# A transformer block in float32 on one core: the last chunk's down projection by seven products, and the gate's operand in half-token pieces

### Which function is being tuned?

```python
h = h + concat(oA, oB) @ w_out
z = rmsnorm(h, mlp_norm_g) @ w_up              # (1024, 4096)
h = h + square(relu(z)) @ w_down               # (4096, 1024)
gate = sigmoid(rmsnorm(h, ple_norm_g) @ w_ple_gate)   # (1024, 1024)
h = h + gate * (p @ w_ple_proj)
return rmsnorm(h, final_norm_g)
```

### What does the change do?

The last chunk's down projection is made by the seven products too, and `last_tile` and `residual` go. The gate's operand and the squares are made in sixteen pieces of one feature tile and one token half, in the order in which `gather` makes them final (`PIECES`): ScalarE makes `z_hi` and the square, VectorE `z_lo`, GpSimd the sum of squares. The pieces stand in four groups of four between the last weight blocks on ScalarE and GpSimd. The squares go through a buffer of two half tiles. The first gate block is made by token halves, the second half first. At the first chunk ("the sibling's"), the weight sum `s_sum` is made earlier on VectorE, the next one there too and no longer on GpSimd, the waits for the operand's sums and rests are finer, and the mean of squares is taken earlier. PSUM banks and counts of semaphores are moved to fit.

```diff
-GATE0 = MLP0 + 7 * LAST_STAGE + 4
+GATE0 = MLP0 + 14 * CHUNKS
...
+DN0 = 32 * (CHUNKS - 1)
+PIECES = [(e, 1, DN0 + 13 + e) for e in range(4)] + [(4 + i, 1, DN0 + 18 + 2 * i) for i in range(4)]
+PIECES += [(4 + i, 0, DN0 + 25 + i) for i in range(4)] + [(e, 0, DN0 + 29 + e) for e in range(4)]
...
+        acc_g = at("acc_g", [P, T], F32, a_z + 42 * KB_)
+        sq_g = at("sq_g", [P, T], F32, a_z + 46 * KB_)
...
-            return bank((0, 4, 2)[t % 3], 2)
+            return bank((2, 4, 0)[t % 3], 2)
...
-        T_BANK = {T1: 0, T2: 1, T3: 4, T4: 5}
+        T_BANK = {T1: 0, T3: 1, T2: 4, T4: 5}
...
+            sp.wait_ge(s_pool, 4 * CHUNKS)
+            sp.wait_ge(s_dve, 4 * CHUNKS)
+            load(GATE0, 0, wgate_v[:, :, 0:P], wait=False)
+            sp.wait_ge(lo_done, product(CHUNKS - 1, 4) + 1)
+            load(GATE0 + 1, 1, wgate_v[:, :, P:2 * P], wait=False)
...
                 elif j == DT - 2:
                     raw_lo(MLP0, slot[0])
-                else:
-                    sum_s2(0)
+                if j == DT - 1:
                     raw_lo(MLP0 + 1, s_sum[:, :])
...
+            def add_pieces(q):
+                for n in range(4 * q, 4 * q + 4):
+                    a = acc_g[:, half_of(PIECES[n][1])]
+                    pool.wait_ge(sq_t, 2 * DT + n + 1)
+                    pool.wait_ge(sq_ok, 2 * DT + 2 + n)
+                    nc.gpsimd.tensor_tensor(a, a, sq_g[:, half_of(n % 2)], ALU.add).then_inc(sq_ok, 1)
...
                 raw_lo(product(c, 3), s_sum[:, :])
                 raw_lo(product(c, 4), slot[1])
                 raw_lo(product(c, 5), a22[:, :])
+                if c == CHUNKS - 1:
+                    add_pieces(0)
                 raw_lo(product(c, 6), a12[:, :])
-            def add_tile(e):
-                pool.wait_ge(sq_t, 2 * DT + e + 1)
-                pool.wait_ge(sq_ok, 2 * DT + 2 + e)
-                nc.gpsimd.tensor_tensor(acc[:, :], acc[:, :], sqt[:, :], ALU.add).then_inc(sq_ok, 1)
-            nc.gpsimd.memset(acc[:, :], 0.0).then_inc(sq_ok, 1)
-            for n in range(4):
-                raw_lo(product(CHUNKS - 1, n), slot[n % 2])
-                if n:
-                    add_tile(2 * n - 2)
-                    add_tile(2 * n - 1)
             for s in range(2):
+                add_pieces(1 + s)
                 raw_lo(GATE0 + s, slot[s])
-                add_tile(DT - 2 + s)
+            add_pieces(3)
...
                 elif n == DT - 2:
                     act.wait_ge(raw_full[0], raw_count(0))
                     first_hi(MLP0, slot[0])
-                elif n == DT - 1:
-                    act.wait_ge(s_dve, 1)
-                    first_hi(MLP0 + 1, s_sum[:, :])
                 if n % 2 == 0 and n:
                     for m in range(1, 4):
                         t_piece(n // 2 - 1, m)
...
                 else:
                     gained_piece(B22, j - 4, j, 1).then_inc(b22_hi, 1)
                 square_half(DT + n)
+                if n == DT - 2:
+                    act.wait_ge(s_dve, 1)
+                    first_hi(MLP0 + 1, s_sum[:, :])
                 if n % 2 == 0:
                     t_piece(j, 0)
-            for m in range(1, 4):
+            t_piece(3, 1)
+            act.wait_ge(s_pool, 1)
+            raw_hi(MLP0 + 2, slot[0])
+            for m in range(2, 4):
                 t_piece(3, m)
...
+            def gate_pieces(q):
+                for n in range(4 * q, 4 * q + 4):
+                    e, r, final = PIECES[n]
+                    o = slice(e * T + r * HALF, e * T + (r + 1) * HALF)
+                    act.wait_ge(dn_free, final)
+                    nc.scalar.activation(z_hi[:, o], h[:, o], ACT.Copy, scale=g_col[:, 16 + e:17 + e]).then_inc(act_hi, 1)
+                    if n >= 2:
+                        act.wait_ge(sq_ok, 2 * DT + 1 + n)
+                    nc.scalar.activation(sq_g[:, half_of(n % 2)], h[:, o], ACT.Square).then_inc(sq_t, 1)
...
-                sum_hi(up_product(c, 2), slot[0], s_pool, 2 * g + 1)
+                if c:
+                    sum_hi(up_product(c, 2), slot[0], s_pool, 2 * g + 1)
...
                 sum_hi(product(c, 5), raw_x[a22][:, :], raw_x_full[a22], 32 * (g + 1))
                 round_down(c, 6, z_sq, 4 * c + 4)
+                if last:
+                    gate_pieces(0)
                 sum_hi(product(c, 6), raw_x[a12][:, :], raw_x_full[a12], 32 * (g + 1))
-                slot_hi(up_product(c + 1, 0), 0, g + 1)
-            round_block(block_hi[1], r22[:, :], z_sq, 4 * CHUNKS - 2)
-            slot_hi(product(CHUNKS - 1, 0), 0, LAST_STAGE)
-            square_hidden(CHUNKS - 1, 2, r12, r12[:, :])
-            round_block(block_hi[2], r12[:, :], z_sq, 4 * CHUNKS - 1)
-            slot_hi(product(CHUNKS - 1, 1), 1, LAST_STAGE)
-            square_hidden(CHUNKS - 1, 3, r21, r21[:, :])
-            round_block(block_lo[RAW[T1]], r21[:, :], z_sq, 4 * CHUNKS)
-            def gained_hi(e):
-                act.wait_ge(ps_free, e + 1)
-                nc.scalar.activation(z_hi[:, e * T:(e + 1) * T], h[:, e * T:(e + 1) * T], ACT.Copy,
-                                     scale=g_col[:, 16 + e:17 + e]).then_inc(act_hi, 1)
-            def square_tile(e):
-                act.wait_ge(sq_ok, 2 * DT + 2 + e)
-                nc.scalar.activation(sqt[:, :], h[:, e * T:(e + 1) * T], ACT.Square).then_inc(sq_t, 1)
-            for e in range(DT):
-                gained_hi(e)
-                square_tile(e)
-                if e == 1:
-                    slot_hi(product(CHUNKS - 1, 2), 0, LAST_STAGE + 1)
-                if e == 3:
-                    slot_hi(product(CHUNKS - 1, 3), 1, LAST_STAGE + 1)
-                if e == 5:
-                    slot_hi(GATE0, 0, LAST_STAGE + 2)
-                if e == 7:
-                    slot_hi(GATE0 + 1, 1, LAST_STAGE + 2)
+                if not last:
+                    slot_hi(up_product(c + 1, 0), 0, g + 1)
+            for s in range(2):
+                gate_pieces(1 + s)
+                slot_hi(GATE0 + s, s, LAST_STAGE + 1)
+            gate_pieces(3)
...
-                if c == 0 and n == 0:
-                    pe.wait_ge(sums_raw, 10)
+                if c == 0 and n < 2:
+                    pe.wait_ge(sums_raw, (10, 15)[n])
                 if x not in STREAMED:
                     if c == 0:
                         pe.wait_ge(t_lo, 16)
...
                 if m >= 4:
                     pe.wait_ge(lo_in[m % 2], stream_count(m))
                 else:
-                    pe.wait_ge((b11_lo, t_lo, b21_lo, b22_lo)[i], (4, 15, 4, 4)[i])
+                    pe.wait_ge((b11_lo, t_lo, b21_lo, b22_lo)[i], (4, 13, 4, 4)[i])
             def up_products(c, n, tiles=range(2)):
...
                 if n == 6:
                     pe.wait_ge(up_sum, 2 * c + 2)
                 for i in tiles:
+                    if (c, n, i) == (0, 1, 1):
+                        pe.wait_ge(t_lo, 14)
...
-            def last_tile(e, row, halves, kks=range(2)):
-                b = product(CHUNKS - 1, e // 2)
-                hi = ((block_hi[0], block_hi[2]), (block_lo[RAW[T1]], block_hi[1]))[row]
-                lo = ((block_lo[B11_LO], block_lo[B12_RAW]), (block_lo[RAW[B21]], block_lo[RAW[B22]]))[row]
-                for half in halves:
-                    for kk in kks:
-                        k = 2 * row + kk
-                        mm = step(bank(2 * (e % 4) + half), k * 2 * P + e % 2 * P, b % 2, hi[half][:, half_of(kk)],
-                                  lo[half][:, half_of(kk)], k == 0, k == 3)
-                return mm
...
-                if c < CHUNKS - 1:
-                    for n in range(7):
-                        products(c, n)
-            pe.wait_ge(lo_done, product(CHUNKS - 1, 0) + 1)
-            pe.wait_ge(op_lo, LAST + 3)
-            for e in range(2):
-                pe.wait_ge(z_pos, 4 * (CHUNKS - 1) + 1 + e)
-                last_tile(e, 0, range(2))
-                last_tile(e, 1, range(1, 2))
-            pe.wait_ge(op_lo, LAST + 4)
-            for e in range(2):
-                last_tile(e, 1, range(1)).then_inc(blk_done if e else p_done, 1)
-            for e in range(2, DT):
-                if e % 2 == 0:
-                    pe.wait_ge(lo_done, product(CHUNKS - 1, e // 2) + 1)
-                if e < 4:
-                    pe.wait_ge(z_pos, 4 * (CHUNKS - 1) + 1 + e)
-                else:
-                    pe.wait_ge(ps_free, e - 3)
-                last_tile(e, 0, range(2))
-                last_tile(e, 1, range(2)).then_inc(blk_done if e % 2 else p_done, 1)
+                for n in range(7):
+                    products(c, n)
...
+            def first_gate():
+                pe.wait_ge(lo_done, GATE0 + 1)
+                pe.wait_ge(dn_free, DN0 + 26)
+                for half, ks in ((1, range(DT)), (0, (4, 5, 6, 7, 0, 1, 2, 3))):
+                    for n, k in enumerate(ks):
+                        pe.wait_ge(act_ok, n + 1 + (0 if half else DT))
```

(117 more changed lines are left out.)

### What did one profiled run look like?

How to read it: one execution, slowest core, us unless ns; L and a number is a source line. 1 busy time by engine, 2 the same in 40 slices (tenths; PEclk the granted TensorE clock), 3 DMA queues, 4 the chain that set the end, 5 groups by cost and what they waited for, 6 DMA issues and landing times.

```text
span 1223.9 us, 14774 instructions
## 1 busy us (share of the span) xinstructions
PE 1197.3 (98%) x5825; PEld 965.4 (79%) x5825; DVE 716.7 (59%) x926; ACT 521.6 (43%) x858; POOL 600.4 (49%) x285
## 2 busy tenths in 40 slices
PE   6999999999999999999999999999999999999997
PEld 5777777877767787788888888888888888888886
DVE  5345556556767467692946929469294692544233
ACT  6345454554655564423424234242342423442233
POOL 3323222232426566555565555655556555475642
PEclk8999999999999999999999999999999999999999
DMA  6811010223611333524325243252432423121203
GB/s 217 281 36 35 18 35 19 46 57 70 190 35 54 114 125 120 206 70 155 120 91 184 69 155 121 95 180 69 155 120 97 179 69 138 43 86 48 65 1 138
DMA packets 104123, 125.75 MB, mean 103 GB/s; under 512 B 21801, under 2 KB 87382, under 8 KB 98678
## 3 DMA queue, kind: packets, MB, share of 16 engines
q1 hardware_dynamic: 103814, 124.18, 30.8%
q10 hardware_dynamic: 240, 0.62, 0.1%
HBM read 111.14 MB, written 16.01 MB: 104 GB/s over the span
## 4 chain that ended last, share of the span: by engine, by line
PE 90%; DVE 5%; ACT 2%; issue 1%; SPq 1%; DMA 1%; POOL 0%; DVEq 0%; ACTq 0%; POOLq 0%
PE ps L1809 49%; PE ps L1493 21%; PE ps L1469 8%; PE ps L1627 3%; PE ps L1604 2%; PE ps L1615 1%; PE ps L1691 1%; DVE nmax L2104 1%; PE ps L1677 1%; PE ps L1664 1%; ACT e_a L1100 1%; DMA x_raw<-in_x 1%; ACT e_large L1073 1%; PE ps L1507 0%; PE ps L1536 0%
## 5 line engine op out<-in xcount | busy, mean ns | idle before, releaser
L883 POOL TENSOR_TENSOR w_lo<-w_raw,w_hi 128x1024 fp32r<-128x1024 f32 x57 | 139.8, 2453 | 148.4 <-ACT w_hi L1009 147.3
L1809 PE MATMUL ps<-block_lo,w_hi 128*128 128x512 f32 x472 | 181.0, 389 | 0.0
L1493 PE MATMUL ps<-u_hi,w_hi 128*128 128x512 f32 x416 | 177.1, 426 | 2.7 <-DVE o_bt L2086 1.7
L1809 PE MATMUL ps<-up_hi,w_hi 128*128 128x512 f32 x448 | 175.5, 392 | 2.3 <-DVE t_lo L2350 2.3
L752 POOL TENSOR_TENSOR w_lo<-w_raw,w_hi 128x1024 fp32r<-128x1024 f32 x38 | 96.0, 2526 | 164.1 <-ACT w_hi L1024 163.9
L1809 PE MATMUL ps<-up_lo,w_hi 128*128 128x512 f32 x448 | 175.0, 391 | 0.0
L1809 PE MATMUL ps<-up_hi,w_lo 128*128 128x512 f32 x448 | 175.0, 391 | 0.0
L1809 PE MATMUL ps<-block_hi,w_hi 128*128 128x512 f32 x440 | 172.1, 391 | 0.0
L1809 PE MATMUL ps<-block_hi,w_lo 128*128 128x512 f32 x440 | 171.3, 389 | 0.0
L1493 PE MATMUL ps<-u_hi,w_lo 128*128 128x512 f32 x416 | 164.2, 395 | 0.0
L1493 PE MATMUL ps<-u_lo,w_hi 128*128 128x512 f32 x416 | 163.8, 394 | 0.0
(11 more groups left out here) (223 smaller groups left out, 2098.0 us busy)
## 6 DMA issues: line engine op xcount, KB each, us to landing
up_lo<-lo_save SPq DMA_DIRECT2D x36, 1024.0 KB, 5.7
w_raw<-in_w_in SPq DMA_DIRECT2D x48, 256.0 KB
w_raw<-in_w_down SPq DMA_DIRECT2D x18, 512.0 KB
w_raw<-in_w_up SPq DMA_DIRECT2D x16, 512.0 KB
raw_x<-in_w_up SPq DMA_DIRECT2D x15, 512.0 KB
raw_x<-in_w_down SPq DMA_DIRECT2D x14, 512.0 KB
x_raw<-in_x SPq DMA_DIRECT2D x8, 512.0 KB, 7.2
h_save<-x_t SPq DMA_DIRECT2D x1, 4096.0 KB, 12.6
```

The costliest lines, as they stand in the source:

```text
L883: nc.gpsimd.tensor_tensor(w_lo[:, s * D:(s + 1) * D], raw, w_hi[:, s * D:(s + 1) * D].bitcast(F32), ALU.subtract).then_inc(lo_done, 1)
L1493: mm = nc.tensor.matmul(bank(bank_), w, xx[:, x0], start=(first and n == 0), stop=(last and n == 2))
L1809: mm = nc.tensor.matmul(o, w, xx, start=(first and m == 0), stop=(last and m == 2), skip_group_check=onto)
```

### How fast was the old version?

| | before |
|---|---|
| measured, median | 1225.94 us |
| the profiled execution's own time | 1225.73 us |
| its span | 1223.9 us |
| mean granted TensorE clock | 0.994 of full |
| TensorE (PE) busy | 1197.3 us, 98% |
| VectorE (DVE) busy | 716.7 us, 59% |
| GpSimd (POOL) busy | 600.4 us, 49% |
| ScalarE (ACT) busy | 521.6 us, 43% |
| DMA, mean | 103 GB/s |

### What did the forecast say?

The prediction took TensorE to bound the kernel, so matmuls removed and gaps added count: 1225.9 - 5.5 (matmuls) - 3.5 (first chunk) + 4.5 (new pipeline with lower clock) = 1221.4 us, range 1218.0 to 1225.5.

### Faster or slower?

Run time went up by 0.73%.

The changed kernel took 1233.94 us (median of 9 runs, 1231.58 to 1235.79), the kernel before 1224.19 us beside it (8 runs). The ratio is 1.0073 with a 95% interval of 1.0062 to 1.0084: slower by 8.9 us (7.6 to 10.3); the two medians stand 9.75 us apart, inside this interval. The profiled execution took 1234.07 us, with a span of 1232.2 us and a mean granted clock of 0.991.

What follows compares the result with a forecast made beforehand.

Steps and rivals of the forecast that it cites:

- first chunk: At its second product, earlier weight sums off GpSimd and finer waits remove TensorE's 2.31 us gap and most slow matmuls: about 3.5 us.
- The bound: Around the change TensorE runs without a gap, so only matmuls taken out and gaps put in count.
- Taken out: In the last down projection, 168 matmuls instead of 192; 24 x 0.228 us saves 5.5 us, all on the path.
- A new serial pipeline at the gate's start: GpSimd's adds and weight rests share a queue, delaying the last product and gate; with lower clock, about 4.5 us added.
- the four places that were forecast: TensorE delays: last product 0.2 us, first gate block 2 us, inside that block 0.7 us, token sums 1.2 us.
- a half-token piece costs ScalarE 0.72 + 0.62 us and GpSimd 1.28 us: At the gate's start, each operand-and-squares piece was priced at these engine times; a GpSimd weight rest at 2.35 us.
- The strongest way to the slower side: Late pieces delay weight splits, gaps reach 10 us or more with slow matmuls, first chunk gives nothing: about 1231 us.

### Why was the prediction wrong?

Forecast were 4.5 us less, 1221.4 us within 1218.0 to 1225.5; measured were 8.9 us more, 1233.94 us. The main cause of the 8.9 us: the sixteen adds of squares that the change puts between the last weight blocks. They hold GpSimd, which makes those blocks' rests, and they shut out VectorE, which makes the rests of the gate's operand. Together that is 12.9 us, of which 4.5 were forecast; a clearing ahead of a weight rest adds 5.0 us, and the two gains that were forecast, 3.9 us at the first chunk and 5.0 us of matmuls, stand against them. With the clearing early and the adds made into equally long memsets that read nothing, the kernel took 1221.48 us instead of 1228.63; with these memsets cut to 8 columns, 1215.62 us against 1224.91 for the kernel before. (Both leave out the sum of squares.) The ledger by these runs, at about 1224.5 us:

| part | predicted | measured | by |
|---|---|---|---|
| first chunk | -3.5 | -3.9 | that part alone on the kernel before, ratio 0.9968 |
| 24 matmuls x 0.228 us | -5.5 | -5.0 | first chunk's part alone to the whole change without clearing and adds: ratio 0.9968 to 0.9927 |
| clearing of the sum ahead of a weight rest | not seen | +5.0 | clearing moved earlier: ratio 1.0073 to 1.0032 |
| adds of squares and operand rests shut each other out | not seen | +7.1 | adds made into memsets of 1263 ns: 1228.63 to 1221.48 us |
| adds' length in GpSimd's queue | +4.5 | +5.8 | memsets cut to 8 columns: ratio 0.9974 to 0.9927 |
| sum | -4.5 | +8.9 | the whole change: +8.9 (7.6 to 10.3) |

Each measured row is a step from one ratio to the next, so the rows add up to the whole by construction (to 9.0 as rounded), and their sum is no separate test of them. By the intervals of the ratios, a row from two of them is uncertain by some 2 to 2.5 us (an estimate). So the clearing and the shut-out are clear of zero, while the 5.8 can't be told from the forecast 4.5, nor the gain of 5.0 from 5.5.

**The bound.** That TensorE bounds the kernel and that only its matmuls and gaps count was right. From the token sums on both kernels take 122.2 us.

**"Taken out", 5.5 us, and the first chunk, about 3.5 us.** Both right within the noise. The first chunk's part alone took 3.9 us off, and in its trace the first two up products run through, 48 matmuls in 10.96 us. With the adds and the clearing out of the way, 5.0 us more came off.

**"A new serial pipeline at the gate's start", 4.5 us with the slow clock.** This was that GpSimd's adds and weight rests in one queue make the last weight blocks late. The mechanism was right, and its size nearly so: without the adds' reads and the clearing, 5.8 us. The trace with the memsets has gaps at three of the four places that were forecast: 0.5 us before the last product (forecast 0.2), 2.1 us before the gate (2), 1.1 us before the token sums (1.2), and none inside the block (0.7). That trace is of the longest of ten executions, with more slow clock than the median one.

**The step that failed** is the pricing of the pieces, "a half-token piece costs ScalarE 0.72 + 0.62 us and GpSimd 1.28 us". Each was taken at its length alone, and VectorE's rests, 0.74 us alone, have no term in the sum; that the two engines hinder each other was put at nothing, and it cost 7.1 us. The rest reads `h` and `z_hi`, both in SBUF, and the add reads two tiles in SBUF: in the changed kernel VectorE's rests took 1.77 us in the median and GpSimd's adds 1.54 us in the mean. With memsets of the same length in place of the adds the rest took 0.74 us in the median. In the changed kernel VectorE so became the chain's engine from 1079 to 1107 us; TensorE waited 3.3 us for it, and 5.6 us for the late weight rests of GpSimd at the last product and the gate.

The Trainium skill states this rule in "SBUF — State Buffer", section "Who interferes with whom": a VectorE instruction with two SBUF inputs contends with a GpSimd instruction that reads SBUF, not with one that only writes it. The traces agree on both halves, 1.77 us beside reading adds and 0.74 us beside memsets. The page also says that an instruction with at most one SBUF input outside the two-port modes does not contend; the additions from PSUM agree, at 0.68 us in the mean. Neither the forecast nor its rivals named this rule.

The sign stood in the trace before, as the durations of one line (L2392, the rests of whole tiles; ns min/median/max):

```profile
L2392 DVE SCALAR_TENSOR_TENSOR z_lo<-h,g_col,z_hi x8: 1283/1285/3347, 1059.2 to 1093.3; 128x1024 fp32r<-128x1024 f32 x8
```

Eight equal instructions, of which one took 3.35 us, one 2.15 and one 1.56, each beside a weight rest of GpSimd. The first of them in the timeline, with GpSimd's weight rest and the add behind it:

```profile
1066.34 2.39 POOL L883 TENSOR_TENSOR w_lo<-w_raw,w_hi 128x1024 fp32r<-128x1024 f32 x1
1066.46 3.35 DVE L2392 SCALAR_TENSOR_TENSOR z_lo<-h,g_col,z_hi 128x1024 fp32r<-128x1024 f32 x1 [1.22 <-ACT z_hi L1382]
1068.69 3.40 POOL L965 TENSOR_TENSOR acc<-acc,sqt 128x1024 f32<-128x1024 f32 x1
```

VectorE's rest ends 1.08 us after the weight rest, not much under its own 1.28 us; the add, 2.45 us in this trace where nothing hinders it, then takes 3.40. With one rest in every 3.6 to 5.7 us there was room for that, and TensorE waited for none of it; with sixteen rests and sixteen adds closely packed there was none.

**Not seen at all: the clearing, 5.0 us.** The memset of `acc_g` (the sum of squares) waited for the last up product and stood ahead of the first down product's weight rest, so 0.95 + 2.32 us of GpSimd came after the product that TensorE had just ended. The gap was 3.38 us, and the 72 matmuls behind it lost another 3 us, because TensorE fell to the lower of its two clock levels, 1.2 GHz, for part of them: starts 0.43 us apart where 0.228 us are usual, granted clock 0.85 from 1044.0 to 1063.3 us. Moving the wait two products forward gave 5.3 us back (1228.63 us). The changed kernel's code has both lines, which the diff ahead of the prediction leaves out; the prediction priced the adds and has no term for the line that clears for them.

**"The strongest way to the slower side", 1231 us, gaps of 10 us or more.** Gaps of 12.3 us and slow matmuls behind them did come about, and 1233.94 us lies beyond even this. But its reason, late pieces that delay the next weight split, covers only a part: 3.4 us of the gaps came from the clearing, the rest was lengthened by the shut-out, and the first chunk did give its 3.9 us. That the number comes near is in part luck.

**A rival that fell.** That the two-deep buffer of squares, at which ScalarE stood up to 3.1 us in three of the four groups, holds back the gate. With four half tiles the kernel took 1228.99 us against 1228.63: the waiting only moved.

What is left open: how much of the 5.0, 7.1 and 5.8 us is gap and how much slow clock behind a gap was not taken apart. Nor was the shut-out between VectorE's rests and GpSimd's weight rests, which stays in the kernels with memsets, measured by itself.

### What carries over to other kernels?

When work is put on GpSimd and VectorE at the same time, look at where the inputs lie, not only at the lengths: two inputs in SBUF on VectorE against an instruction of GpSimd that reads SBUF do not simply overlap: here a rest and an add took 1.7 us for each pair, where they take 0.74 and 1.28 us alone. A spread within one group of equal instructions (1.28 us median, 3.35 us at most) in the old trace is the sign, and it becomes the price when the gaps between them are filled.

In a queue that feeds the bounding engine, every small instruction ahead of the next feed counts, a clearing too; give it the earliest wait that is true for its memory. And a gap of 3.4 us on TensorE cost about 5 us in the measured times, since the matmuls behind it ran slowly (3 us more than usual for 72 of them in the trace).

### What did the runs show of the hardware?

A GpSimd memset of 128 x 1392 float32 took 1.26 us and left VectorE's two-input rests at 0.74 us; an add of 128 x 512 float32, 1.28 us alone, stretched them to 1.77 us and was itself stretched to 1.54 us in the mean. A weight rest of 128 x 1024 on GpSimd, 2.40 us alone, took 2.80 us beside them, and the VectorE rest beside it 2.83 us. Where rests and adds followed each other closely, successive rests started 1.68 to 1.71 us apart: more than the longer of the two alone (1.28 us), less than both in a row (0.74 + 1.28 = 2.02 us). VectorE's additions with one input in PSUM kept their 0.68 us beside the same adds.
